# Row scaling ahead of the last addition, projections between transpositions, and another split of the final norm

### Which function is being tuned?

```python
def _rms_norm(t, gain, eps=1e-6):
    t32 = t.astype(jnp.float32)
    t32 = t32 * lax.rsqrt(jnp.mean(t32 * t32, axis=-1, keepdims=True) + eps)
    return t32.astype(t.dtype) * gain

for layer in range(2):
    h = _rms_norm(x, attn_norm[layer])
    (d_q, d_k, d_v, m_cq, m_ckv, m_krope, r_q, r_k, r_v, r_g) = _split_cols(h @ w_in[layer])
    ...
    mixed = jnp.concatenate([o_diff, o_mla, o_ret], axis=-1)
    x = x + mixed @ w_out[layer]
    h = _rms_norm(x, ffn_norm[layer])
    x = x + (jax.nn.silu(h @ w_gate[layer]) * (h @ w_up[layer])) @ w_down[layer]
return _rms_norm(x, final_norm)
```

### What was edited?

VectorE scales rows 4 to 7 for the next layer's norm (and for the final norm) at the end of a layer, before it adds the last product. TensorE's 28 filler matmuls ahead of the layer are gone; after the transpositions of rows 4 to 7 it does the projections of units 0 to 5, with the transpositions of rows 0 to 3 between them. ScalarE rounds the first weights before the high parts of rows 4 to 7, and squares rows 0 to 3 after these. In the final norm rows 4 to 7 are multiplied from the scaled copies (4, 5 and 7 on GpSimd, 6 on VectorE), and rows 0 to 3 are squared in halves, the left ones early, with one root for the four. Two smaller moves: filler matmuls ahead of a wait in the feed-forward start, and GpSimd's retention rotation ahead of a multiplication.

```diff
 def z_bank(u):
-    return O_BANK if u < T and u % 2 else Z_BANK
+    return u if u < KH else O_BANK if u < T and u % 2 else Z_BANK
+FINAL_POOL, FINAL_DVE = (4, 5, 7), (6, 0, 1, 2, 3)
+FINAL_ORDER = (4, 5, 6, 0, 1, 7, 2, 3)
 # TensorE, start of a layer
-keep_clock(28, NORM_BANKS[-1])
 transpose_rows(rows, "n_xn", 4)
-transpose_rows(rows1, "n_xn", 8)
 ring_empty()
+project_early(0)
+project_early(1)
+transpose_rows(rows1, "n_xn", 8, range(KH))
+project_early(2)
+transpose_rows(rows1, "n_xn", 8, range(KH, KD))
+project_early(3)
+ring_empty()
+project_early(4)
+project_early(5)
 # TensorE, feed-forward start
+                            if not has_before and m == 0:
+                                keep_clock({7: 14, 4: 9}.get(p, 0), 3)
                             pe.wait_ge(S["f_lo"], L * PER["f_lo"] + g * 14 + (7 * m + i + 1))
...
-                                    keep_clock({7: 12, 4: 9}.get(p, 0), 3)
 # ScalarE, start of a layer
-                for i, t in enumerate(NORM_TILES):
-                    if t % 4 == 0:
-                        act.wait_ge(S[f"x_in{t // 4}"], 16)
-                    square_rows(0, i, t, "x_done", i + 1)
-                act.wait_ge(S["params_in"], L * PER["params_in"] + PER["params_in"])
-                high_rows(1, attn_gain)
-                weights(0)
-                high_rows(0, attn_gain)
+                for half in (1, 0):
+                    act.wait_ge(S[f"x_in{half}"], 16)
+                    for i in range(4):
+                        n = 4 * (1 - half) + i
+                        square_rows(0, n, 4 * half + i, "x_done", n + 1)
+                    if half:
+                        weights(0)
+                        act.wait_ge(S["params_in"], L * PER["params_in"] + PER["params_in"])
+                    high_rows(half, attn_gain)
 # VectorE, start of a layer
-                scale_rows(range(4, T), 1, (rows1, rows))
-
-                low_rows(1, attn_gain, range(4))
+                low_rows(1, attn_gain)
                 scale_rows(range(4), 2, (rows1, rows))
-                low_rows(1, attn_gain, range(4, KD))
                 low_rows(0, attn_gain)
 # VectorE, end of a layer
+                dve.wait_ge(S["d_x12"], L * PER["d_x12"] + 4)
+                scale_rows(range(4, T), PER["n_rstd"] + 1, (rows1, rows))
                 take_down(3)
 # VectorE, final norm
+            for t in FINAL_DVE:
+                if t >= 4:
+                    dve.wait_ge(S["n_xn"], DEPTH * PER["n_xn"] + t - 3)
+                    scaled = dve.tensor_tensor(X[:, t, :], rows[:, t - 4, :], final_gain[:], ALU.mult)
+                else:
+                    dve.wait_ge(S["f_rstd"], 1)
+                    scaled = dve.scalar_tensor_tensor(X[:, t, :], X[:, t, :], row_rstd[:, t:t + 1], final_gain[:], ALU.mult, ALU.mult)
 # GpSimd, start of a layer
-                inverse_roots(0, [(4, T), (0, 4)], 0)
+                inverse_roots(0, [(4, T)], 0)
                 weights(0)
+                inverse_roots(0, [(0, 4)], 1)
 # GpSimd, final norm
+            for t in FINAL_POOL[:2]:
+                final_scale(t)
+            pool.wait_ge(S["f_sq"], 8)
...
+            inverse_root(row_rstd[:, 0:4], row_ms[:, 0:4]).then_inc(S["f_rstd"], 1)
+            for t in FINAL_POOL[2:]:
+                final_scale(t)
```

More of the change, by code:

```diff
@@ L414, in hybrid_block_kernel @@
     m_msq = small(2, T)
+    left_ss = m_msq[:, 0, 0:4]
     m_rs = small(2, T)
@@ L432, in hybrid_block_kernel @@
         S |= {name: ctx.enter_context(nc.semaphore(name)) for name in
-              ("passed", "const_in", "x_in0", "x_in1", "pos_in", "tab_dve", "tab_act", "ident_ok", "half_ok", "final_in", "f_sq", "f_ms", "f_rstd", "f_scaled", "y_pool", "y_dve",
+              ("passed", "const_in", "x_in0", "x_in1", "pos_in", "tab_dve", "tab_act", "ident_ok", "half_ok", "final_in", "f_sq", "f_ms", "f_rstd", "y_pool", "y_dve",
                  "y_out0", "y_out1", "y_out2", "y_out3")}
@@ L498, in mixed_blocks @@
             return MIXED_BLOCKS[u - 5:u - 4] if u >= 5 else []
-        FINAL_POOL = 4
-        NORM_TILES = (4, 5, 6, 7, 0, 1, 2, 3)
+        EARLY_UNITS = 6
+        FINAL_POOL, FINAL_DVE = (4, 5, 7), (6, 0, 1, 2, 3)
+        FINAL_ORDER = (4, 5, 6, 0, 1, 7, 2, 3)
         def slot(chunk):
@@ L712, in _ @@
             sp.dma_start(final_gain[:], final_norm.partition_broadcast(P)).then_inc(S["final_in"], 16)
-            for i, t in enumerate(NORM_TILES):
-                if i < FINAL_POOL:
-                    sp.wait_ge(S["y_pool"], i + 1)
+            for i, t in enumerate(FINAL_ORDER):
+                if t in FINAL_POOL:
+                    sp.wait_ge(S["y_pool"], FINAL_POOL.index(t) + 1)
                 else:
-                    sp.wait_ge(S["y_dve"], i + 1 - FINAL_POOL)
+                    sp.wait_ge(S["y_dve"], FINAL_DVE.index(t) + 1)
                 sp.dma_start(out[0].rearrange("(t p) d -> t p d", p=P)[t], X[:, t, :]).then_inc(S[f"y_out{i % 4}"], 16)
@@ L774, in project @@
                             pe.wait_ge(S["z_free"], L * PER["z_free"] + u)
-                        elif u >= 2:
+                        elif u >= EARLY_UNITS:
                             pe.wait_ge(S["z_free"], L * PER["z_free"] + u - 1)
+                        elif u == 0:
+                            pe.wait_ge(S["x_done"], L * PER["x_done"] + X_CREDIT)
                     bank = banks[:, z_bank(u), 0:n]
@@ L790, in keep_clock, with project_early @@
                                   ident_r[:].unsqueeze(1).to_broadcast([P, 4, P]), start=True, stop=True)
-                keep_clock(28, NORM_BANKS[-1])
                 transpose_rows(rows, "n_xn", 4)
-                transpose_rows(rows1, "n_xn", 8)
                 ring_empty()
+                def project_early(u):
+                    project(u, tile_of(u), 0, w_diff[0], 3 * P)
+                project_early(0)
[7 more added lines that the diff above has]
+                project_early(5)
                 def diff_project(u, part):
-                    if 0 <= u < DIFF_UNITS:
+                    if EARLY_UNITS <= u < DIFF_UNITS:
                         project(u, tile_of(u), u // T, w_diff[u // T % 2], 3 * P, (part,))
@@ L1654, in _ @@
                             act.activation(d_s1[:, j, :], banks[:, j, :], ACT.Copy).then_inc(S["d_s1"], 1)
[L1657 to L1665, removed]
+            for i in range(4):
+                act.wait_ge(S["x_done"], DEPTH * PER["x_done"] + i + 1)
+                act.wait_ge(S["n_sq"], DEPTH * PER["n_sq"] + i)
+                act.activation(row_square[:], X[:, 4 + i, :], ACT.Square, accum_out=row_ss[:, 4 + i:5 + i]).then_inc(S["n_sq"], 1)
+            act.wait_ge(S["n_sq"], DEPTH * PER["n_sq"] + 4)
+            for t in range(4):
+                act.wait_ge(S["d_x11"], (DEPTH - 1) * PER["d_x11"] + t + 1)
+                if t:
+                    act.wait_ge(S["f_sq"], t)
+                act.activation(row_square[:, 0:512], X[:, t, 0:512], ACT.Square, accum_out=left_ss[:, t:t + 1]).then_inc(S["f_sq"], 1)
+            for t in range(4):
+                act.wait_ge(S["x_done"], DEPTH * PER["x_done"] + 4 + t + 1)
+                act.wait_ge(S["f_sq"], 4 + t)
+                act.activation(row_square[:, 0:512], X[:, t, 512:D], ACT.Square, accum_out=row_ss[:, t:t + 1]).then_inc(S["f_sq"], 1)
         @block.vector
@@ L1702, in _ @@
             dve.wait_ge(S["tab_act"], 1)
+            for t in range(4, T):
+                dve.wait_ge(S["n_rstd"], 1)
+                dve.tensor_scalar(rows[:, t - 4, :], X[:, t, :], row_rstd[:, t:t + 1], None, ALU.mult).then_inc(S["n_xn"], 1)
             with dve.Fori(0, DEPTH) as L:
@@ L2236, in _ @@
                         take_down(DN_ORDER[e // PAIRS - 1])
+                dve.wait_ge(S["d_x12"], L * PER["d_x12"] + 4)
+                scale_rows(range(4, T), PER["n_rstd"] + 1, (rows1, rows))
                 take_down(3)
             dve.wait_ge(S["final_in"], 16)
[L2241 to L2246, removed]
+            for t in FINAL_DVE:
[5 more added lines that the diff above has]
+                    scaled = dve.scalar_tensor_tensor(X[:, t, :], X[:, t, :], row_rstd[:, t:t + 1], final_gain[:], ALU.mult, ALU.mult)
+                scaled.then_inc(S["y_dve"], 1)
         @block.gpsimd
@@ L2259, in inverse_roots @@
                 def inverse_roots(norm, groups, done):
-                    squared = norm * T
+                    squared = norm * T + (4 if norm == 0 and done else 0)
                     for i, (start, end) in enumerate(groups):
@@ L2381, in _ @@
                     a = step - 3
+                    if step - 2 in ret_unit_at:
+                        n = ret_unit_at[step - 2]
+                        pool.wait_ge(S["rope_ab"], L * PER["rope_ab"] + ROPE_RET + n + 1)
+                        pool.tensor_tensor(r_rot[n], r_ab[0][:].rearrange("p v s d -> p v (s d)"),
+                                           r_ab[1][:].rearrange("p v s d -> p v (s d)"), ALU.add).then_inc(S["rope_sum"], 1)
```

(21 more changed lines are left out.)

### What does the profiler show before the change?

The page is one execution under the profiler, slowest core; times in us unless marked ns, Lnnn a source line. Parts: engine busy times, 40 slices in busy tenths (PEclk is TensorE's granted clock), DMA queues, the critical chain, the costliest instruction groups (busy, mean ns, idle before and its releaser), DMA issues. The chain is left out here.

```text
span 2653.8 us, 43318 instructions
## 1 busy us (share of the span) xinstructions
PE 2555.7 (96%) x13184; PEld 2191.7 (83%) x13184; DVE 1533.7 (58%) x3045; ACT 1095.6 (41%) x2503; POOL 1014.2 (38%) x1161
## 2 busy tenths in 40 slices
PE   7999988999999999999999999989999999999997
PEld 6999977878788888888889998777887888888886
DVE  4667555472655454577657765545727454545785
ACT  4444544262522232344444545434634222223444
POOL 2455422174254545201035554222823544451012
PEclk8999999999999999999999999999999999999999
DMA  5111011024233233573331101012222233337533
GB/s 181 29 34 35 20 38 38 22 72 151 68 107 108 85 112 110 177 266 96 103 109 34 36 20 41 6 38 79 90 90 81 92 113 107 97 97 257 199 96 123
DMA packets 238651, 242.68 MB, mean 91 GB/s; under 512 B 27904, under 2 KB 171008, under 8 KB 238464
## 3 DMA queue, kind: packets, MB, share of 16 engines
q1 hardware_dynamic: 238464, 240.43, 28.1%
HBM read 172.75 MB, written 67.63 MB: 91 GB/s over the span
## 5 line engine op out<-in xcount | busy, mean ns | idle before, releaser
L2469 POOL TENSOR_TENSOR fw_a_lo<-fw_a_raw,fw_a_hi 128x512 fp32r<-128x512 f32 x132 | 179.1, 1357 | 458.7 <-DVE fw_s_raw L2052 458.7
L2469 POOL TENSOR_TENSOR fw_s_lo<-fw_s_raw,fw_s_hi 128x512 fp32r<-128x512 f32 x176 | 231.8, 1330 | 55.0 <-ACT fw_s_hi L1542 55.0
L733 PE MATMUL banks<-ht_hi,da_hi 128*128 128x512 f32 x496 | 192.9, 389 | 0.0
L733 PE MATMUL banks<-ht_lo,da_hi 128*128 128x512 f32 x496 | 192.9, 389 | 0.0
L733 PE MATMUL banks<-ht_hi,da_lo 128*128 128x512 f32 x496 | 192.9, 389 | 0.0
L733 PE MATMUL banks<-w_diff_hi,ht_hi 128*128 128x384 f32 x512 | 180.3, 352 | 6.4 <-DVE ht_lo L1729 4.3
L733 PE MATMUL banks<-w_diff_hi,ht_lo 128*128 128x384 f32 x512 | 172.4, 337 | 0.0
L733 PE MATMUL banks<-w_diff_lo,ht_hi 128*128 128x384 f32 x512 | 172.1, 336 | 0.0
L2297 POOL TENSOR_TENSOR qk_rot<-rope_a,rope_b 128x512 f32<-128x512 f32 x64 | 82.7, 1293 | 201.7 <-DVE rope_b L1758 201.7
L1786 DVE TENSOR_REDUCE stats<-banks 128x1 f32<-128x1024 f32 (+3 forms) x192 | 138.6, 749 | 26.3 <-PE banks L944 20.5
L1616 ACT ACTIVATE u_two<-u_two 128x512 f32<-128x512 f32 x42 | 26.6, 632 | 280.4 <-DVE u_two L2163 280.4
(11 more groups left out here) (357 smaller groups left out, 7535.5 us busy)
## 6 DMA issues: line engine op xcount, KB each, us to landing
da_raw<-act_scratch SPq DMA_DIRECT2D x154, 256.0 KB, 2.7
fw_a_raw<-in_w_gate_dram SPq DMA_DIRECT2D x88, 256.0 KB, 3.0
act_scratch<-act_s SPq DMA_DIRECT2D x66, 256.0 KB, 3.0
w_diff_raw<-in_w_in_dram SPq DMA_DIRECT2D x24, 512.0 KB, 5.6
fw_a<-in_w_up_dram SPq DMA_DIRECT2D x44, 256.0 KB, 3.2
fw_a_raw<-in_w_up_dram SPq DMA_DIRECT2D x44, 256.0 KB, 2.9
act_scratch<-act_zero SPq DMA_DIRECT2D x44, 256.0 KB, 2.4
act_scratch<-act_one SPq DMA_DIRECT2D x44, 256.0 KB, 2.8
```

The lines of the kernel that those rows point to most:

```text
L733: mm = pe.matmul(bank, lhsT, rhs, start=first and i == 0, stop=last and i == len(pairs) - 1, skip_group_check=resumes)
L2469: pool.tensor_tensor(w[1][:], w[2][:], w[0][:].bitcast(F32), ALU.subtract).then_inc(S["f_lo"], 1)
```

### What were the times without the change?

| | before |
|---|---|
| median of 3 runs (lowest to highest) | 2656.21 us (2654.86 to 2657.5) |
| the profiled execution: time, span | 2655.61 us, 2653.8 us |
| TensorE busy | 2555.7 us, 96% |
| VectorE busy | 1533.7 us, 58% |
| ScalarE busy | 1095.6 us, 41% |
| GpSimd busy | 1014.2 us, 38% |
| mean granted clock of TensorE | 0.99 |

### What was predicted before the run?

TensorE, busy 96% of the span, was taken as the bound. About 8.5 us gained between layers, less some 2.5 given back, 0 to 1 lost in the first layer, no tail gain: 6 us faster, 2650 us, range 2645 to 2655.

### Did it help?

The kernel needs nearly the same time, 0.29% more.

The changed kernel takes 2664.53 us (median of 7 runs, 2660.21 to 2667.39); the kernel before took 2655.24 us in the same series (7 runs, 2653.87 to 2658.72). The ratio of the two kernels' runs is 1.0029, with a 95% interval of 1.0018 to 1.004: 0.3% slower. The profiled execution of the changed kernel took 2665.07 us, its span is 2663.0 us against 2653.8 us, 9.2 us more.

A forecast was written before the change was run, and what follows sets the result against it.

The forecast's parts named there:

- Some 2.5 us go back: Start of the second layer: rotations wait behind the other half's low parts, TensorE waits for them, some 2.5 us lost.
- some 7 of the 13 us: Second layer: first projection at 1336 us, not 1349.2; four projections and the other half's transpositions end near 1357, not 1366.
- the sentence on the slower side: Tile 7 held until VectorE ends, delaying three stores; rotations starve TensorE longer; its clock falls: 2659 us, chance 0.06.
- the forecast's reason: Start of a layer: rotations wait behind the other half's low parts and TensorE then waits for them, some 2.5 us.
- The first projection of the second layer: Start of the second layer: first projection estimated at 1336 us instead of near 1349.2; about 8.5 us gained before the give-back.
- In the first layer ... 0 to 1 us lost: Start of the first layer: first projection moves only from 39 to about 34 us; the same give-back leaves 0 to 1 lost.
- The tail: Final norm: if GpSimd's tile 7 product and VectorE's four of 1.28 us exclude each other, they end as before: no gain.

### Why was the prediction wrong?

The forecast was 6 us faster, 2650 us (2645 to 2655), with 0.06 for slower; the kernel became 0.3% slower, 2664.5 us. Point by point:

- **The main cause.** The new order puts six projections ahead of the first transposition of a rotated unit and so leaves nothing to run while the later units are rotated. In the first layer the rotations of units 0 and 1 were done at 59.80 us, but TensorE transposed them only at 65.22 us, when its projections were through. VectorE stood still for 8.30 us before it could go on to unit 2, whose rotation stands behind the parts made from unit 0's transposition. Then TensorE waited 7.0 us in each layer for the rotations of units 2, 3 and 4, and its clock was granted at half from about 70.6 to 80.8 us. So the first scores come 10.3 us later in the first layer and 3.2 us later in the second, though the first projections come 5.2 and 12.5 us sooner. In the kernel before each rotation ran beside the next unit's projection of about 4.1 us, and TensorE did not wait there. With four projections ahead in place of six the waits before units 3 and 4 were gone, and the kernel took 0.9998 times the time of before, in place of 1.0029.
- **The step that failed: "Some 2.5 us go back, because rotations wait behind the other half's low parts and TensorE then waits for them."** Here both the reason and the size were wrong. The other half's low parts were done at 55.07 us, and none of TensorE's waits behind the projections came from them. The waits of 3.42, 1.10 and 2.45 us came from TensorE's own order, as above, and from the 1.81 us of the next weights that GpSimd does between the rotations of units 3 and 4. In the second layer the forecast let some 7 of the 13 us by which the first projection was to come sooner be lost again (the other half's transpositions and the 2.5 us); the stretch from there to the first scores grew by 15.7 us. The clock had no term in the sum; it stood only in the sentence on the slower side. Filler matmuls put into these waits, with the rotations as late as before, kept the clock full and shortened the way from unit 4's transposition to the scores by 2.7 us in the first layer.
- **Fewer early projections** do not mend it, and there the forecast's reason shows. With two units projected ahead TensorE waited 5.4 us for unit 0's rotation, which VectorE began behind the other half's low parts, and the time was 1.0011 times that of before (0.9991 to 1.003). With four the waits were 4.4 us, 2.1 of them before the first two units, whose rotations came behind the low parts, and the time 0.9998 times (0.9989 to 1.0008).
- **The first projection of the second layer** was forecast at 8 us after the products and came at 10.15 us, from 22.66. This gain is real; it was all spent before the first scores. Of the 15.7 us that the stretch from projection to scores grew, 3.3 us are the other half's 32 transpositions that now lie in it, 7.0 us the waits, and most of the rest matmuls at half clock.
- **"In the first layer ... 0 to 1 us lost"** failed by the same term: 34 us for the first projection was right (33.94), and the same waits and the same spell of half clock made it 10.3 us lost.
- **The tail** was forecast without gain, because GpSimd and VectorE might exclude each other, so that the last multiplications end about where they did. That came true: VectorE's last product ends 12.91 us after TensorE's last product, 12.64 before. Tile 7's product on GpSimd began 0.07 us ahead of VectorE's four, whose first took 3.35 us and not 1.28. The tail still lost 1.9 us, 1.6 of it behind VectorE's last product, where the forecast had no term: 4.80 us to the end of the span and not 3.16, with only stores left; why these took longer is not shown. With tile 7 given to VectorE ahead of the root the tail took 14.9 us, against 17.7 and, before the change, 15.8.
- **The two smaller moves** were given no time at all. Alone on the kernel before they made it 0.47% faster (2645.2 us against 2656.9): a wait of 4.80 us of TensorE in the latent attention is gone, and one of 3.9 us at the feed-forward start fell to 0.8. They paid for about half of what the new start and tail lost.
- **The sentence on the slower side** had most of what came true, at 2659 us with a chance of 0.06: rotations that starve TensorE and a fallen clock. With tile 7 it was the other way round: VectorE was held by tile 7's product, not tile 7 by VectorE. The sum itself had 2.5 us for the starving and nothing for the clock and the tail.

What stays open: the order that the main cause points to, six projections ahead with the transpositions of units 0 and 1 between the last of them, was not run. The share of the loss that is clock alone is open too. With fillers in the waits the kernel came out 0.27% under the kernel before, 15 us under the changed one; only some 5 us of that are the half clock right behind the waits, in the two layers. The remainder lies at the first projections, ahead of the fillers, and at the start of the latent attention, and no run shows what moved those spells.

### What carries over to other kernels?

Before dense matmuls are pulled ahead of a chain through other engines, ask what will cover the chain afterwards: an earlier start is worth only what reaches the next point where all meet (here the first scores), so count to that point and not to the first matmul. Write down the in-order queue of each engine for the new order, with the chores (weight parts, low parts) that stand between two links of the chain, and price TensorE's clock behind every new wait of some microseconds. And look for small waits in the middle: two small moves gave 0.47%, more than the 6 us that the forecast gave to the whole change.

### What did the runs show of the hardware?

A wait of TensorE can be paid twice. In the kernel before, one wait of 4.80 us in the latent attention is followed by half clock through the next 7 us. The timeline line of its end, and the window:

```profile
445.14 0.45 PE L926 MATMUL banks<-ident,m_q 128*96 128x128 f32 x1 [4.80 <-DVE mpt L1811]
...
445.00:452.00 7.00, 6.72 (x24) 5.79 (x25) 4.93 (x11) 4.69 (x10) 3.65 (x4) 0.51 0.02 5
```

In the changed kernel 7.0 us of waits in three pieces were followed by half clock to about 80.8 us, though TensorE was busy again from 75 us on. Fillers, 28 in all, issued about every 0.24 us, kept it at 1.00 there. It is not so behind every wait: at the start of the latent attention waits of 1.04, 0.19 and 0.98 us were followed by half clock in the changed kernel (0.51 from 364 to 371 us) and, with the same lengths, by full clock in the kernel before (1.00 from 354 to 361 us).

A VectorE product with two SBUF inputs and a GpSimd product exclude each other both ways. When VectorE was first, in the kernel before, GpSimd's product took 3.41 us; when GpSimd was first, in the changed one, VectorE's first of four took 3.35 us and the others 1.27. The start of VectorE's product in the kernel before (GpSimd's began at 2641.03 us):

```profile
2640.94 1.28 DVE L2245 SCALAR_TENSOR_TENSOR X<-X,stats,final_gain 128x1024 f32<-128x1024 f32 x1 [0.42 <-POOL stats L2255]
```

The line of VectorE's instruction in the changed kernel, with shortest, median and longest ns:

```profile
L2273 DVE SCALAR_TENSOR_TENSOR X<-X,stats,final_gain x4: 1271/1272/3352, 2651.3 to 2656.9; 128x1024 f32<-128x1024 f32 x4
```

The Trainium skill says so in SBUF — State Buffer, section "SBUF: two separate sides": the shared port pair is an exclusive lock held for the whole instruction, and the one that starts first has it. The trace agrees: GpSimd's product ran from 2651.19 to 2653.53 us and VectorE's first took 2.07 us longer than its 1.28. Before the last addition, too, VectorE's scaling of four row tiles took 7.03 us beside two products of GpSimd, and 2.74 us where GpSimd stood still.
